# Front of an encoder-block kernel: another order of the first loads and of the first waits

### What is the reference?

```python
def rms_norm(x, g, eps=NORM_EPS):
    xf = x.astype(jnp.float32)
    y = xf * lax.rsqrt(jnp.mean(xf * xf, axis=-1, keepdims=True) + eps)
    return (y * g.astype(jnp.float32)).astype(x.dtype)

def rope_tables(positions, dim):
    inv_freq = ROPE_THETA ** (-jnp.arange(0, dim, 2, dtype=jnp.float32) / dim)
    ang = positions.astype(jnp.float32)[..., None] * inv_freq
    return jnp.cos(ang), jnp.sin(ang)
...
    cos_r, sin_r = rope_tables(positions, MLA_ROPE_DIM)
    cos_d, sin_d = rope_tables(positions, DIFF_HEAD_DIM)
...
        h = rms_norm(x, g_mix[layer])
        proj = h @ w_in[layer]
        c_q, c_kv, k_rope, dq, dk, dv = jnp.split(proj, split_pts, axis=-1)
...
        lam = (jnp.exp(jnp.sum(lambda_q1[layer].astype(jnp.float32) * lambda_k1[layer].astype(jnp.float32)))
               - jnp.exp(jnp.sum(lambda_q2[layer].astype(jnp.float32) * lambda_k2[layer].astype(jnp.float32))) + lambda_init)
```

### What was edited?

SyncE loads the gain columns first; the constants `cf`, the positions and the lambda rows are issued once x's fourth block of tile 0 is in. GpSimd's queue issues the matrix of ones first, then two blocks of x, the first weight block, and the other two blocks of x. The lambda rows have a semaphore of their own. ScalarE's squares and VectorE's gain wait for the columns (and x) only; VectorE waits for the lambda rows behind tile 0, ahead of their products, and ScalarE waits for `cf` and the positions at the sines. TensorE takes the sums of the squares of tile 0 in pairs between the matmuls of its first product, where they stood ahead of it.

```diff
--- before.py
+++ after.py
@@ -173,7 +173,7 @@
     SUM_AT.update({15 + j: [(3, j)] for j in range(5)})
     FORD = [(t, kind) for t in range(4) for kind in range(2)]
     FM = {x: i + 1 for i, x in enumerate(FORD)}
-    c_pos, c_ld, c_cb = k.sem("c_pos"), k.sem("c_ld"), k.keep("c_cb")
+    c_pos, c_ld, c_lam, c_cb = k.sem("c_pos"), k.sem("c_ld"), k.sem("c_lam"), k.keep("c_cb")
     w_ld = k.keep("pw_ld", 9)
     x_ld = k.keep("px_ld", 7)
     lam_s, lam_e, ang, tab = (k.sem(n) for n in ("lam_s", "lam_e", "ang", "tab"))
@@ -201,8 +201,8 @@
             def load(b):
                 e.dma_start(out=ring[SLOT[b]], in_=k.pst[b]).then_inc(w_ld[SLOT[b]], 16)
 
-            def load_x(t):
-                for q in range(4):
+            def load_x(t, parts=range(4)):
+                for q in parts:
                     s = x_ld[q] if t == 0 else x_ld[3 + t]
                     e.dma_start(out=xT[:, t * 16 + 4 * q:t * 16 + 4 * q + 4, :], in_=k.xp[t, q]).then_inc(s, 16)
 
@@ -210,9 +210,10 @@
                 e.wait_ge(r_dv, r + 1)
                 e.tensor_tensor(out=dst, in0=ru[r % 2], in1=rw[r % 2], op=ALU.add).then_inc(r_ad, 1)
 
+            e.dma_start(out=k.cb[:], in_=k.cb_d).then_inc(c_cb, 16)
+            load_x(0, (0, 1))
             load(PL)
-            e.dma_start(out=k.cb[:], in_=k.cb_d).then_inc(c_cb, 16)
-            load_x(0)
+            load_x(0, (2, 3))
             for c in range(1, 7):
                 load(PL + c)
             load_x(1)
@@ -274,11 +275,12 @@
 
         @block.sync
         def _(e):
+            e.dma_start(out=cols[:], in_=k.cols_d).then_inc(c_ld, 16)
+            e.wait_ge(x_ld[3], 16)
+            e.dma_start(out=cf[:], in_=k.cf_d).then_inc(c_pos, 16)
             e.dma_start(out=posi, in_=k.pos.partition_broadcast(128)).then_inc(c_pos, 16)
-            e.dma_start(out=cf[:], in_=k.cf_d).then_inc(c_pos, 16)
-            e.dma_start(out=cols[:], in_=k.cols_d).then_inc(c_ld, 16)
             for i in range(4):
-                e.dma_start(out=lamb[:, i, :], in_=k.lam_d[i:i + 1, :].partition_broadcast(128)).then_inc(c_ld, 16)
+                e.dma_start(out=lamb[:, i, :], in_=k.lam_d[i:i + 1, :].partition_broadcast(128)).then_inc(c_lam, 16)
             for t in range(4):
                 e.wait_ge(kr_ok, t + 1)
                 e.dma_start(out=k.KR[:, tsl(t)], in_=stP[t]).then_inc(s_kr, 16)
@@ -341,8 +343,6 @@
 
             e.wait_ge(c_cb, 16)
             nstat = 0
-            for j in range(8):
-                stat_x(0, j)
             for i, (t, c) in enumerate(LSEQ):
                 if i >= 4:
                     t4, c4 = LSEQ[i - 4]
@@ -352,6 +352,8 @@
                         e.wait_ge(r_dv, KRI.index(i - 4) + 1)
                 e.wait_ge(*landed(PL + c))
                 for kc in range(16):
+                    if i == 0 and kc % 2 == 0:
+                        stat_x(0, kc // 2)
                     if c == 0 and kc % 2 == 0:
                         e.wait_ge(xg, 8 * t + kc // 2 + 1)
                     m = e.matmul(out=bank(i % 4), lhsT=ring[SLOT[PL + c]][:, kc * 128:kc * 128 + 128], rhs=xT[:, 16 * t + kc, :], start=kc == 0, stop=kc == 15)
@@ -459,6 +461,7 @@
 
             def table(i, cdst, sdst):
                 e.wait_ge(ang, i + 1)
+                e.wait_ge(c_pos, 32)
                 e.activation(out=cdst, in_=cdst, func=AF.Sin, scale=TWO_PI)
                 e.activation(out=sdst, in_=sdst, func=AF.Sin, scale=cf[:, 2:3]).then_inc(tab, 1)
 
@@ -487,8 +490,7 @@
                     e.wait_ge(l_st, x - 3)
                 e.activation(out=sql[x % 4], in_=bank(LAT[x] % 4), func=AF.Square).then_inc(l_sq, 1)
 
-            e.wait_ge(c_ld, 80)
-            e.wait_ge(c_pos, 32)
+            e.wait_ge(c_ld, 16)
             for j in range(8):
                 squares(0, j)
             rms(0)
@@ -601,9 +603,10 @@
 
             e.memset(ap=sm[:, EPS6:EPS6 + 1], constant=1e-6)
             e.memset(ap=sm[:, EPS5:EPS5 + 1], constant=1e-5)
-            e.wait_ge(c_ld, 80)
+            e.wait_ge(c_ld, 16)
             gain(0)
             tiny(0)
+            e.wait_ge(c_lam, 64)
             own(e.tensor_tensor(out=lamb[:, 0, :], in0=lamb[:, 0, :], in1=lamb[:, 1, :], op=ALU.mult))
             own(e.tensor_tensor(out=lamb[:, 2, :], in0=lamb[:, 2, :], in1=lamb[:, 3, :], op=ALU.mult))
             e.reduce_sum(out=sm[:, 5:6], in_=lamb[:, 0, :], axis=AX.X)
```

### What does the profiler show before the change?

How to read it: one execution, slowest core, us unless ns; L and a number is a source line. 1 busy time by engine, 2 the same in 40 slices (tenths; PEclk the granted TensorE clock), 3 DMA queues, 4 the chain that set the end, 5 groups by cost and what they waited for, 6 DMA issues and landing times.

```text
span 3557.1 us, 44788 instructions; the slowest of 8 cores (3530.0 to 3557.1 us)
## 1 busy us (share of the span) xinstructions
PE 3409.7 (96%) x15752; PEld 1480.5 (42%) x15752; DVE 1366.5 (38%) x1840; ACT 1045.1 (29%) x1543; POOL 442.3 (12%) x643
## 2 busy tenths in 40 slices
PE   5899998989999999899999999999999999999997
PEld 2344443333333345344444444444434444444443
DVE  3476533777777831332233320001233333331003
ACT  4500114878787842500000000003340000000001
POOL 1033320111111110200000000000110000000000
PEclk9999999999999999999999999999999999999999
DMA  9345543765577476554444466766565555556444
GB/s 153 51 101 109 107 130 96 118 83 125 83 131 107 82 194 142 152 97 76 79 73 82 71 137 122 139 114 142 107 172 107 107 107 108 100 108 148 75 79 118
DMA packets 293374, 393.93 MB, mean 111 GB/s; under 512 B 176931, under 2 KB 204579, under 8 KB 292388
## 3 DMA queue, kind: packets, MB, share of 16 engines
q0 software_dynamic: 73520, 233.40, 37.5%
q1 hardware_dynamic: 219638, 157.67, 17.9%
HBM read 474.35 MB, written 78.14 MB: 155 GB/s over the span
## 4 chain that ended last, share of the span: by engine, by line
PE 73%; DMA 4%; ACT 3%; DVE 2%; issue 1%; POOL 0%; ACTq 0%; DVEq 0%; POOLq 0%; SPq 0%
PE psA L1477 17%; PE psB L1455 9%; PE psA L1462 9%; PE psB L1462 9%; PE psA L1455 9%; PE psA L1410 6%; DMA arena<-arena 3%; PE psB L890 3%; PE psA L854 2%; PE psB L868 2%; PE psA L840 2%; PE psA L857 2%; PE psA L1384 1%; PE psB L879 1%; PE psA L1337 1%
## 5 line engine op out<-in xcount | busy, mean ns | idle before, releaser
L1477 PE MATMUL psA<-arena 128*128 128x512 bf16 x2816 | 617.7, 379 | 0.0
L1097 POOL DMA_DIRECT2D arena<-wst x328 | 175.9, 540 | 1977.5 <-PE psA L1477 535.5
L1477 PEld LDWEIGHTS psA<-arena 128*128 128x128 bf16 x2816 | 275.5, 98 | 332.1
L1462 PE MATMUL psB<-arena 128*128 128x512 bf16 x1408 | 318.3, 379 | 0.0
L1455 PE MATMUL psA<-arena 128*128 128x512 bf16 x1408 | 318.3, 379 | 0.0
L1462 PE MATMUL psA<-arena 128*128 128x512 bf16 x1408 | 318.3, 379 | 0.0
L1455 PE MATMUL psB<-arena 128*128 128x512 bf16 x1408 | 318.2, 379 | 0.0
L959 ACT ACTIVATE arena<-psA 128x1024 bf16<-128x1024 f32 x256 | 262.2, 1024 | 56.2 <-PE psA L857 52.1
L954 ACT ACTIVATE arena<-psA 128x1024 bf16<-128x1024 f32 x256 | 261.6, 1022 | 55.2 <-DMA arena<-arena 29.8
L1698 DVE TENSOR_TENSOR arena<-psA,arena 128x512 f32<-128x512 f32 x64 | 44.3, 691 | 560.2 <-PE psA L1477 560.2
L1410 PE MATMUL psA<-arena 128*128 128x512 bf16 x1024 | 231.1, 379 | 2.5 <-DMA arena<-s_mix 2.5
(11 more groups left out here) (165 smaller groups left out, 3629.0 us busy)
## 6 DMA issues: line engine op xcount, KB each, us to landing
arena<-wst POOLq DMA_DIRECT2D x296, 512.0 KB, 6.4
arena<-s_x SPq DMA_DIRECT2D x48, 512.0 KB, 8.3
arena<-pst POOLq DMA_DIRECT2D x36, 512.0 KB, 7.7
arena<-xt SPq DMA_DIRECT2D x32, 512.0 KB, 6.9
s_x<-arena SPq DMA_DIRECT2D x64, 256.0 KB, 2.9
arena<-wst POOLq DMA_DIRECT2D x32, 384.0 KB, 6.1
arena<-xp POOLq DMA_DIRECT2D x16, 512.0 KB, 52.4
s_qkd<-arena SPq DMA_DIRECT2D x64, 128.0 KB, 2.5
```

Of the source, the lines that this page charges most:

```text
L1097: e.dma_start(out=ring_place(k, i)[:, 0:n, :], in_=k.wst[k.stream.block(name), :, 0:n, :]).then_inc(k.w_ld[i % RING], 16)
L1462: m = e.matmul(out=bank(b + 1), lhsT=place(("u", p, f))[:, c, :], rhs=H[:, c, tsl(t)], start=c == 0, stop=c == 15)
L1477: m = e.matmul(out=bank(i % 4), lhsT=place(("d", p, n, f // 16))[:, f % 16, :], rhs=act(f)[:, tsl(t)], start=f == 0, stop=f == NFC - 1)
```

### What were the times without the change?

| what | value |
|---|---|
| median of 3 runs | 3577.03 us |
| lowest of the runs | 3563.13 us |
| the profiled execution's own time | 3558.88 us |
| its span on the slowest core (core 3) | 3557.1 us |
| TensorE busy in the whole span | 3409.7 us (96%) |
| TensorE busy from 0 to 30 us | 0 us |
| TensorE busy from 50 to 78 us (28 us) | 23.19 us |
| TensorE busy from 100 to 200 us | 91.02 us |
| TensorE busy from 200 to 400 us | 200.00 us |
| ScalarE's first instruction | 30.68 us, released by the load of the lambda rows |
| granted TensorE clock, mean of the span | 0.989 |

### Faster or slower?

Change in run time: +0.27%.

The changed kernel took 3576.56 us in the median of 22 runs, the kernel before 3566.93 us in 22 runs. The ratio is 1.0027, with a 95% interval from 1.0014 to 1.0040. That is 9.6 us more (0.0027 x 3566.93), between 5.0 and 14.3: a small loss, clear of noise, inside 2%. A part of the executions of both kernels was disturbed (up to 4208 us), and the ratio leaves those out.

The account below looks back on a forecast made before the run. TensorE, busy without a gap from about 200 us, passes front shifts to the end; VectorE's table bounds tile 1. Tile 0's -17 us is not kept, tile 1 adds +8.5: net +8.5, 3585 us, range 3562 to 3604.

Parts of the forecast that it names:

- The head of the kernel gains, but the gain is not kept: Kernel's head: x's fourth block at about 21 us, tile 0's gain near 24 instead of 41; -17 us, none kept.
- The second joint: Behind the seventh block: VectorE's table, cast at 43.18 us, holds the sines, then squares (68.88) and tile 1 (78.31).
- The order of the late loads: Before the table: issued at 21 us, cf 4.5 us, positions 6, four lambda rows 20; together 51.5, cast previously 43.18.
- A shift of the cast is a shift of the end: From table to end: table, sines, squares and tile 1 shift by 8 to 9 us; nothing after has slack.
- The size: Whole kernel: -17 us on tile 0, none kept; +8.5 us at tile 1; net +8.5.
- The strongest way to the other side: Lambda rows land by about 32 us, tile 1 starts near 70, 8 us earlier: 3569 us; no separate chance given.

### Why was the prediction right?

The prediction was 3585 us with a range of 3562 to 3604, and +8.5 us over the 3577.03 it started from. The kernel took 3576.56 us in the median, and +9.6 us (5.0 to 14.3) against the kernel before. The absolute time lies 8 us under the prediction because the kernel before itself has its median at 3566.93 us over 22 runs. The 3577.03 was the median of only three executions. The difference is what the argument was about, and it held in sign and size, in part by luck: terms missed in both directions and cancelled. The range would have held an unchanged time as well, so it is the chain of waits that tests the forecast, and not the range.

**The main cause.** The change issues the lambda rows (and the positions) behind x's fourth block of tile 0, at about 23 us, beside a queue of x and weights that stays full. They land at 53.7 us. VectorE does the lambda work ahead of the angle table, so the table, whose first step is the cast of the positions, starts at 54.9 us for 43.2, the sines wait for the table, the squares of tile 1 stand behind the sines on ScalarE, and TensorE stands 29.5 us. With the wait for x's fourth block taken out and everything else of the change left in, the kernel took 0.9978 of the time before (0.9958 to 0.9997) for 1.0027 (1.0014 to 1.0040) with it. With that wait kept and only VectorE's lambda work moved behind the angle table, the table started at 37.9 us in the mean of the cores for 54.9, and the next part of the stage (16 further weight blocks against all of x, behind the four tiles) at 167.7 for 185.4 (172.0 before).

**The head of the kernel gains, but the gain is not kept: right.** x's fourth block was forecast at 21 us and tile 0's gain near 24, instead of 41. The trace has the release by the fourth block at 23.0 us and the end of the gain at 26.2, for 41.2 before: 15.0 us, where 17 were forecast. (Five blocks of 512 KB at 170 GB/s are 15.4 us; the forecast did not say where the other 5.6 us of its 21 came from.) TensorE's work in tile 0 began at 16.6 us for 33.2. None of that reaches the end, since tile 1 hangs on the table.

**The second joint: only half of it was seen.** The forecast had the start of tile 1 bound by VectorE's angle table. In the kernel before, that table was itself held by the head: the cast of the positions at 43.18 us stood right behind tile 0's gain (ended at 41.2) and the small lambda operations, and VectorE waited for no load there. ScalarE came to the sines at 63.88 us without idling, from its copy of the sixth product and while the seventh still ran, not behind it (62.64 to 66.26), and the table had been done at 63.4. So the table would have followed the gain of the head, and it did where the rows came in time: with the wait for x's fourth block taken out, tile 0's last gain ended at 33.0 us and the cast followed at 35.2. What kept it back in the changed kernel were first of all the late rows; with the lambda work moved behind the table it started at 37.9 us, and then waited for the positions.

**The order of the late loads: the right cause, and a sum that came out by luck.** The sum was 21 us for x, 4.5 for the constants, 6 for the positions and 20 for the lambda rows, together 51.5. Measured on the slowest core: 23.0 for x, the constants landed 9.3 us behind that, the positions at 38.7 (23.41 + 15.3, so 6.4 us after the constants), and the last lambda row 14.9 us after the positions, at 53.7. The constants cost twice the estimate (4.8 us more), the rows a quarter less (5.1 us), the positions came as forecast. The three together took 30.6 us, for 30.5 forecast, only because the two misses cancel. The 3.4 us between 51.5 and the cast at 54.91 are x's fourth block, 2.0 us later, and a term that was left out: the four small lambda operations and one more between the rows' landing and the cast (53.66 to 54.91, 1.25 us). The estimate of 5 us for each row had come from the kernel before, where the four landed between 13.1 and 26.3 us after their issue.

The late loads came slowly though SyncE's queue held nothing else. The Trainium skill, page "DMA: Bandwidth & Descriptors", section "Queues, rings and completion order", says that each transfer engine takes turns between the queues that have work, a packet at a time. The traces agree as far as they show it: the 2 KB of constants, issued from the idle queue of SyncE, took 9.3 us beside the running queue of x and weights and 1.7 us at the start, and weight blocks kept landing in the same stretch (TensorE was released by them at 34.5, 39.5 and 45.0 us), so neither queue shut the other out. What the single packets did, no run here shows.

**A shift of the cast is a shift of the end: right.** Five kernels with the cast between 35.0 and 86.0 us (mean of the cores) had the next part of the stage 129.8 to 130.6 us behind it, as the kernel before and the changed one had (130.1 and 130.5). With SyncE's wait extended to the x of tile 1 the cast came 44.1 us later than before and the time rose by 41.4 us (33.9 to 48.9). The reason given, that TensorE is busy without a gap from about 200 us on, holds to 400 us only: from 200 to 1000 us it was busy 760.8 us of 800 in the kernel before. The shift passed these later gaps all the same: the mean span of the cores moved by -5.7 us with the wait taken out, by -6.2 us with the lambda work behind the table and by +42.5 us with the longer wait, where the next part of the stage had moved by -6.3, -4.3 and +44.1 us.

**The size.** +8.5 us was forecast; the next part of the stage came 13.4 us later in the mean of the cores and the time 9.6 us (5.0 to 14.3). The terms that were too small are x's fourth block and the small operations ahead of the cast, which put the cast at 51.5 instead of 54.9; and it was compared with the slowest core's 43.18, while the mean of the cores before was 41.9. That the time of the slowest core came so near to the forecast is luck as far as the runs tell: the mean span of the cores in the changed kernel was 14.5 and 15.6 us above two means of the kernel before, on chips that may differ from its own. The interval of the time holds the 13.4 us of the trace.

**The strongest way to the other side** was lambda rows that land by about 32 us, with tile 1 near 70 us and 8 us gained. With SyncE's wait for x's fourth block they did not come so early. Without that wait they did (VectorE used them at 34.0 us without waiting): the cast was at 35.2 us, tile 1's first product at 70.5, and the time 7.8 us (1.1 to 15.0) below the kernel before.

**TensorE's clock had almost no part in the difference.** TensorE stood for 29.5 us, from 52.3 to 81.8. Its granted clock, of its two levels of 2.4 and 1.2 GHz, was full up to 52.3 us, 0.50 of full from 60 to 86 us and 0.51 from 86.0 to 90.4; the sums of tile 1 took 1.96 us for four matmuls, where two took 0.59 at full clock. But the kernel before had the same low clock there: TensorE stood 3.6 us ahead of these sums, and its mean clock was 0.67 from 70.0 to 74.0 us and 0.52 from 74.0 to 78.3. From the start of ScalarE's squares of tile 1 to its next table load it was 8.93 us in the changed kernel (80.64 to 89.57) and 8.64 before (68.88 to 77.52), so the longer pause cost 0.3 us more there. The first product of tile 1 then ran at full clock, 15 matmuls in 3.40 us (0.23 each), as before (16 in 3.62).

### What carries over to other kernels?

Before holding a load back, find its first reader and what stands behind that reader in program order on the same engine: here the lambda rows, whose result ScalarE first read at 88 us in the kernel before, stood ahead of the table that everything needed. Where two waits stand in series, what is won at the first is lost unless the second moves too. The releaser of the second wait in the trace is not enough to tell: in the kernel before, no load held the table. The program order ahead of it told that the rows could.

### What did the runs show of the hardware that was not expected?

- The load of the constants is 2 KB. Issued at 1.5 us, with SyncE's wait for x's fourth block taken out, it took 1.7 us to land (1.7 to 3.4 over the cores); issued at 23 us beside the full queue, 9.3 us. The four lambda rows of 64 KB, behind the positions, landed within 14.9 us of them, 3.7 us each.
- Four lambda rows, 256 KB together, issued in the first 3.3 us beside the first loads of x put x's fourth block back by about 6 us on seven cores of eight, and by 0.6 us on the eighth (22.54 for 21.94). At the 170 GB/s of the full queue 256 KB are 1.5 us, so small rows cost the urgent load several times their bytes.
- The cores of one execution differed by 6.0 us in the cast in the changed kernel (52.84 to 58.85) and by 3.7 before (39.48 to 43.18). One core's timeline is a poor ground for a term of a few us.
